# Attention of two neighbouring chunks as one unit, with their second key blocks in one block of 128 partitions

**Trace summary.** The page is one execution under the profiler, slowest core; times in us unless marked ns, Lnnn a source line. Parts: engine busy times, 40 slices in busy tenths (PEclk is TensorE's granted clock), DMA queues, the critical chain, the costliest instruction groups (busy, mean ns, idle before and its releaser), DMA issues.

```text
span 1121.9 us, 21253 instructions; the slowest of 8 cores (1113.3 to 1121.9 us)
## 1 busy us (share of the span) xinstructions
PE 1069.4 (95%) x7194; PEld 602.2 (54%) x7250; DVE 582.9 (52%) x1170; ACT 456.3 (41%) x1052; POOL 388.1 (35%) x408
## 2 busy tenths in 40 slices
PE   3999999999999999999999999999999997879996
PEld 1554444444555565444466666666666665634442
DVE  0321567666978833766631232223232355479996
ACT  1321455666555521222231232332232334657774
POOL 2220111121332232000016554545554567126564
PEclk9999999999999999999999999999999998989998
DMA  9995650455950569334628988998677799694633
GB/s 144 164 162 77 111 77 12 66 78 75 147 72 10 76 191 138 151 151 151 131 50 117 136 114 116 117 106 112 87 92 100 92 118 115 94 261 117 202 150 123
DMA packets 126856, 129.09 MB, mean 115 GB/s; under 512 B 55039, under 2 KB 119423, under 8 KB 121887
## 3 DMA queue, kind: packets, MB, share of 16 engines
q0 software_dynamic: 66784, 70.26, 47.9%
q1 hardware_dynamic: 59965, 57.46, 18.9%
HBM read 169.39 MB, written 24.99 MB: 173 GB/s over the span
## 4 chain that ended last, share of the span: by engine, by line
PE 89%; DMA 4%; issue 2%; DVE 2%; ACT 1%; SPq 1%; POOL 1%; DVEq 0%; ACTq 0%; POOLq 0%
PE psA L685 28%; PE pC L799 11%; PE pa L817 10%; PE pb L817 10%; PE pg L817 10%; PE pE L932 9%; PE pc L830 3%; DMA xb<-xcat 2%; PE pS L703 2%; PE pOD L721 2%; SPq L588 1%; DMA cw<-cwin 1%; PE psQ L763 1%; ACT zt L1093 1%; PE pT L782 1%
## 5 line engine op out<-in xcount | busy, mean ns | idle before, releaser
L685 PE MATMUL psA<-W,B 128*128 128x512 bf16 x865 | 201.3, 383 | 11.6 <-DMA W<-wina 7.2
L1514 POOL TENSOR_TENSOR E<-cmask,wp 128x640 bf16<-128x640 bf16 x128 | 163.1, 1294 | 77.0 <-PE pc L830 76.3
L685 PEld LDWEIGHTS psA<-W,B 128*128 128x128 bf16 x896 | 84.4, 99 | 111.8 <-issue 20.5
L817 PE MATMUL pa<-x1T,cw 128*128 128x368 bf16 (+1 forms) x768 | 128.0, 319 | 0.6 <-DMA cw<-cwin 0.3
L817 PE MATMUL pb<-x1T,cw 128*128 128x368 bf16 (+1 forms) x768 | 127.9, 318 | 0.0
L685 PE MATMUL psA<-B,W 128*128 128x368 bf16 x768 | 125.9, 319 | 0.0
L817 PE MATMUL pg<-x1T,cw 128*128 128x368 bf16 (+1 forms) x720 | 119.4, 318 | 0.0
L1288 DVE SCALAR_TENSOR_TENSOR S<-pc,consts_sb,S 128x140 f32<-128x140 f32 x128 | 40.5, 358 | 122.9 <-ACT sq L1043 122.4
L817 PEld LDWEIGHTS pb<-x1T,cw 128*128 128x128 bf16 x768 | 73.9, 97 | 43.6
L685 PEld LDWEIGHTS psA<-B,W 128*128 128x128 bf16 x768 | 72.2, 98 | 46.9 <-issue 6.3
L817 PEld LDWEIGHTS pa<-x1T,cw 128*128 128x128 bf16 x768 | 73.6, 97 | 43.9 <-issue 0.9
(11 more groups left out here) (182 smaller groups left out, 1541.1 us busy)
## 6 DMA issues: line engine op xcount, KB each, us to landing
W<-wina POOLq DMA_DIRECT2D x20, 1024.0 KB, 17.2
cw<-cwin POOLq DMA_DIRECT2D x13, 1536.0 KB, 20.1
x32c<-xcat SPq DMA_DIRECT2D x9, 1024.0 KB, 6.1
x1s<-x32c SPq DMA_DIRECT2D x9, 1024.0 KB, 3.8
x32e<-x1s SPq DMA_DIRECT2D x8, 1024.0 KB, 7.0
y_p<-x32e SPq DMA_DIRECT2D x7, 1024.0 KB, 3.9
xb<-xcat POOLq DMA_DIRECT2D x10, 512.0 KB, 26.7
Up<-Ust SPq DMA_DIRECT2D x128, 36.0 KB, 4.0
```

Of the source, the lines that this page charges most:

```text
L685: ins = pe.matmul(psA[c % 2][:, 0:cols], lhsT=lhsT(kk), rhs=rhs(kk), start=(kk == 0), stop=(kk == 15))
L817: ins = pe.matmul(phases(p[it % 2], n), lhsT=W[:, kk % 4 * 128:kk % 4 * 128 + 128], rhs=x1T[:, kk, :, t0:t0 + n], start=(kk == 0), stop=(k ...
L1514: pool.tensor_tensor(out=E4[k % NE][:], in0=cmask[:].unsqueeze(1).unsqueeze(3).broadcast_to([128, 5, 16, 8]), in1=wp[ct % 3][:, k % 8, :]. ...
```

**Timings so far.**

| | us |
|---|---|
| time, median of 3 runs | 1125.6 |
| the profiled execution's own time | 1122.94 |
| its span on the slowest core | 1121.9 |
| busy: TensorE, its weight loads | 1069.4, 602.2 |
| busy: VectorE, ScalarE, GpSimd | 582.9, 456.3, 388.1 |
| attention, first score to last division (from the trace) | 119.6 to 399.6 |

**Computes.**

```
# prompt: 8192 frames, nc = 128 chunks; kb, vb hold 3 chunks (192 keys) per chunk of queries
s = einsum('bcqkgd,bclkd->bckgql', qb, kb) * scale          # 64 queries x 4 heads of a group, 192 keys
s = where(key_chunk >= 0, s, -inf)
m = max(max(s), sink);  p = exp(s - m)
p = p / (sum(p) + exp(sink - m))
o = einsum('bckgql,bclkd->bcqkgd', p, vb)
y = (o * silu(g)) @ w_out
# sample: 16 frames of a running stream, 128 cached keys and its 16 new ones
```

**Modification.** Sixteen of a head pair's 17 prompt chunks are joined into eight units of two chunks; the last chunk and the two sample streams stay units of one. The second blocks of a unit of two, 64 keys each, now share one block of 128 partitions (chunk n's keys on the partitions from 64n), as products of a quarter of the array in place of half of it. The exponentials of the two second blocks of both heads are one instruction of 512 columns. A step that makes the scores of a unit of two makes no values; they come in the next step, and the two divisions are spread over two steps. The products of the values are ordered by numerators and denominators, and within them by first and second blocks, the heads in turn. A wait for the first head's second blocks stands before those of the second head. In kmB, the mask of the second blocks, an even chunk's upper 64 partitions are no longer masked (where that key chunk is a valid one): they hold the keys of the odd chunk of the unit.

```
--- before.py
+++ after.py
@@ -74,6 +74,16 @@
     return items
 
 
+def attn_units():
+
+    units = []
+    for jj in range(4):
+        k = 19 * jj
+        units += [(k + 2 * i, k + 2 * i + 1) for i in range(8)]
+        units += [(k + 16,), (k + 17,), (k + 18,)]
+    return units
+
+
 def stage_a():
 
 
@@ -82,8 +92,9 @@
 
 
     ev, pending, done, settled = [], [], {}, {}
-    num = {"c": 0, "t": 0, "r": 0, "f": 0, "e": 0, "m": 0, "ns": 0, "nv": 0}
-    items = attn_items()
+    num = {"c": 0, "t": 0, "r": 0, "f": 0, "e": 0, "m": 0, "ns": 0, "nv": 0, "nd": 0}
+    items, units = attn_items(), attn_units()
+    later = []
 
     def flush(n):
         batch = pending[:n]
@@ -112,25 +123,28 @@
         num["c"] += 1
         num["m"] += 1
 
-    def ready(k):
-        kind, _, _, j, jj, _, _ = items[k]
-        return k < len(items) and ("q", jj, j // 2 if kind == "p" else 9) in settled
-
-    def score():
-        ev.append(("score", num["ns"]))
-        num["ns"] += 1
+    def ready(u):
+        kind, _, _, j, jj, _, _ = items[units[u][0]]
+        return ("q", jj, j // 2 if kind == "p" else 9) in settled
+
+    def divide(k, queries):
+        ev.append(("div", k, queries and k % 2 == 1))
+        num["nd"] += 1
 
     def attend(queries):
-        k = num["nv"]
-        if k == len(items) or not ready(k):
-            return
-        if num["ns"] == 0:
-            score()
-            return
-        if num["ns"] == k + 1 < len(items) and ready(k + 1):
-            score()
-        ev.append(("value", k, queries and k % 2 == 1))
-        num["nv"] += 1
+        if later:
+            divide(later.pop(), queries)
+        made, scored = num["ns"], False
+        if made < len(units) and made <= num["nv"] + 1 and ready(made):
+            ev.append(("score", made))
+            num["ns"] += 1
+            scored = True
+        u = num["nv"]
+        if u < made and not (scored and len(units[u]) == 2):
+            ev.append(("value", u))
+            num["nv"] += 1
+            divide(units[u][0], queries)
+            later.extend(units[u][1:])
 
     for i in range(2):
         ev.append(("x", i))
@@ -170,9 +184,9 @@
             if pending:
                 flush(min(2, len(pending)))
             attend(False)
-        assert num["nv"] >= min(19 * (j + 2), len(items))
+        assert num["nd"] >= min(19 * (j + 2), len(items))
         ev.append(("end", 6 + j))
-    assert num["nv"] == len(items)
+    assert num["nd"] == len(items)
     return ev, done
 
 
@@ -267,9 +281,9 @@
     p = px
     P1, P2, ck16 = [], [], []
     for i in range(2):
-        t, p = sb("P1_%d" % i, [128, 512], BF, p)
+        t, p = sb("P1_%d" % i, [128, 2, 2, 256], BF, p)
         P1.append(t)
-        t, p = sb("P2_%d" % i, [128, 512], BF, p)
+        t, p = sb("P2_%d" % i, [128, 2, 256], BF, p)
         P2.append(t)
         t, p = sb("ck16_%d" % i, [128, 512], BF, p)
         ck16.append(t)
@@ -460,7 +474,7 @@
     rot1_dve, rot_dve, q16_pool = sem("rot1_dve"), sem("rot_dve"), sem("q16_pool")
     qT_pe, qT_dve = sem("qT_pe"), sem("qT_dve")
 
-    S_pe, P_act, PV_pe = sem("S_pe"), sem("P_act"), sem("PV_pe")
+    S_pe, S2_pe, P_act, PV_pe = sem("S_pe"), sem("S2_pe"), sem("P_act"), sem("PV_pe")
     den_dve, rcp_dve, ln_act, rcp_act, og_dve, gated_pool = (
         sem(x) for x in ("den_dve", "rcp_dve", "ln_act", "rcp_act", "og_dve", "gated_pool"))
 
@@ -486,6 +500,7 @@
     EV, EVAC = stage_a()
     ITEMS = attn_items()
     NI = len(ITEMS)
+    UNITS = attn_units()
     FLUSH_OF = {p[3]: e[1] for e in EV if e[0] == "flush" for p in e[3] if p[0] != "c"}
     N_EVAC = sum(len(e[3]) for e in EV if e[0] == "flush")
 
@@ -686,43 +701,70 @@
             if k1 == 16:
                 ins.then_inc(proj_pe, 1)
 
-        def scores(k):
-            kind, i1, i2, j, jj, nq, qc0 = ITEMS[k]
+        def scores(u):
+            kind, _, _, j, jj, nq, _ = ITEMS[UNITS[u][0]]
+            pair = len(UNITS[u]) == 2
             pe.wait_ge(qT_dve, EVAC["q", jj, j // 2 if kind == "p" else 9])
+            if u >= 1:
+                pe.wait_ge(P_act, 3 * u)
             for h in range(2):
-                u = 2 * k + h
                 hs_ = slice(h * 64, (h + 1) * 64)
-                if u >= 3:
-                    pe.wait_ge(P_act, u - 2)
-                for blk in range(2):
-                    if kind == "s" and blk == 0:
-                        keys = KTc[hs_, jj, i1, :]
-                    else:
-                        it = i2 if blk else i1
-                        keys = KT[hs_, jj, it * 128:(it + 1) * 128]
-                    ins = pe.matmul(pS[u % 3][:, 256 * blk:256 * blk + 4 * nq].rearrange("p (g q) -> p g q", g=4), lhsT=keys,
-                                    rhs=B2[hs_, jj * 4:(jj + 1) * 4, qc0:qc0 + nq], start=True, stop=True)
+
+                def product(out, keys, qc0):
+                    return pe.matmul(out.rearrange("p (g q) -> p g q", g=4), lhsT=keys,
+                                     rhs=B2[hs_, jj * 4:(jj + 1) * 4, qc0:qc0 + nq], start=True, stop=True)
+
+                def second_blocks():
+                    for n, k in enumerate(UNITS[u]):
+                        _, _, i2, _, _, _, qc0 = ITEMS[k]
+                        if pair:
+                            rows = slice(64 * n, 64 * n + 64)
+                            keys = KT[hs_, jj, i2 * 128 + 64 * n:i2 * 128 + 64 * n + 64]
+                            ins = product(pS[2][rows, 256 * h:256 * h + 256], keys, qc0)
+                        else:
+                            ins = product(pS[h][:, 256:256 + 4 * nq], KT[hs_, jj, i2 * 128:(i2 + 1) * 128], qc0)
+                    return ins
+
+                if h == 0:
+                    second_blocks().then_inc(S2_pe, 1)
+                for n, k in enumerate(UNITS[u]):
+                    _, i1, _, _, _, _, qc0 = ITEMS[k]
+                    keys = KTc[hs_, jj, i1, :] if kind == "s" else KT[hs_, jj, i1 * 128:(i1 + 1) * 128]
+                    ins = product(pS[h][:, 256 * n:256 * n + 4 * nq], keys, qc0)
+                if h == 1:
+                    pe.wait_ge(S2_pe, u + 1)
+                    ins = second_blocks()
                 ins.then_inc(S_pe, 1)
 
-        def values(k):
-            kind, i1, i2, _, jj, nq, qc0 = ITEMS[k]
-            n4 = 4 * nq
-            pe.wait_ge(P_act, 2 * k + 2)
-            if k == 0:
+        def values(u):
+            k0, jj, n4 = UNITS[u][0], ITEMS[UNITS[u][0]][4], 4 * ITEMS[UNITS[u][0]][5]
+            pair = len(UNITS[u]) == 2
+            pe.wait_ge(P_act, 3 * u + 3)
+            if k0 == 0:
                 pe.wait_ge(proj_act, 20)
                 pe.wait_ge(v_ld, 32)
-            if k >= 2:
-                pe.wait_ge(og_dve, k - 1)
-            for h in range(2):
-                hs_ = slice(h * 64, (h + 1) * 64)
-                cs_ = slice(jj * 128 + h * 64, jj * 128 + (h + 1) * 64)
-                v1 = Vc[:, i1, cs_] if kind == "s" else V[:, i1, cs_]
-                p1, p2 = P1[k % 2][:, h * n4:(h + 1) * n4], P2[k % 2][:, h * n4:(h + 1) * n4]
-                pe.matmul(pOD[k % 2][hs_, 0:n4], lhsT=v1, rhs=p1, start=True, stop=False)
-                pe.matmul(pOD[k % 2][hs_, 0:n4], lhsT=V[:, i2, cs_], rhs=p2, start=False, stop=True)
-                pe.matmul(pOD[k % 2][hs_, 256:256 + n4], lhsT=onesb[:, 0:64], rhs=p1, start=True, stop=False)
-                ins = pe.matmul(pOD[k % 2][hs_, 256:256 + n4], lhsT=onesb[:, 0:64], rhs=p2, start=False, stop=True)
-            ins.then_inc(PV_pe, 1)
+            if UNITS[u][-1] >= 2:
+                pe.wait_ge(og_dve, UNITS[u][-1] - 1)
+            p1, p2 = P1[u % 2], P2[u % 2]
+            for c0, denominators in ((0, False), (256, True)):
+                for n, k in enumerate(UNITS[u]):
+                    kind, i1, _, _, _, _, _ = ITEMS[k]
+                    for h in range(2):
+                        hs_ = slice(h * 64, (h + 1) * 64)
+                        cs_ = slice(jj * 128 + h * 64, jj * 128 + (h + 1) * 64)
+                        v1 = Vc[:, i1, cs_] if kind == "s" else V[:, i1, cs_]
+                        pe.matmul(pOD[k % 2][hs_, c0:c0 + n4], lhsT=onesb[:, 0:64] if denominators else v1,
+                                  rhs=p1[:, h, n, 0:n4], start=True, stop=False)
+                for n, k in enumerate(UNITS[u]):
+                    _, _, i2, _, _, _, _ = ITEMS[k]
+                    rows = slice(64 * n, 64 * n + 64) if pair else slice(0, 128)
+                    for h in range(2):
+                        hs_ = slice(h * 64, (h + 1) * 64)
+                        cs_ = slice(jj * 128 + h * 64, jj * 128 + (h + 1) * 64)
+                        ins = pe.matmul(pOD[k % 2][hs_, c0:c0 + n4], lhsT=onesb[rows, 0:64] if denominators else V[rows, i2, cs_],
+                                        rhs=p2[rows, h, 0:n4] if pair else p1[:, h, 1, 0:n4], start=False, stop=True)
+                    if denominators:
+                        ins.then_inc(PV_pe, 1)
 
         blk = 0
```

(35 more changed lines are left out.)

**Forecast.** TensorE was taken to bound the attention stage; savings of 0.32 and 0.24 us (0.56) less 0.40 for shape changes gave 0.16 us a pair, times 32 pairs 5 us: 1120 us forecast, range 1108 to 1137.

**Outcome.** Run time went up by 3.5%.

The kernel after took 1162.99 us against 1124.67 us before: ratio 1.0349, 95% interval 1.0336 to 1.0361. The forecast was 1120 us.

The account below looks back on a forecast made before the run.

Parts of the forecast that it names:

- only TensorE's own time counts: Attention stage: TensorE, busy for 98.5 to 100%, sets the time; VectorE at 67 and 83% and ScalarE at 60 and 53% do not.
- nine slots in place of twelve: Score and value products of a pair of chunks: small products run four at a time, 3 + 6 slots, 0.32 us less.
- a gap of 0.12 us twice: Between scores and values: 0.33 us less two slots; it goes twice a pair, 0.24 us saved.
- five changes of shape: Tile shape changes inside a step, two in scores, three in values: 0.6 us a pair at most, taken as 0.4.
- The way to the slower side that I had named: Small products not at once, 0.20 us per shape change: about 0.5 us lost a pair, 1141 us; over 2% slower 0.04.
- ScalarE's saving: Exponentials for a pair of chunks: five in place of eight of 459 to 465 ns, claimed to lie off the path.
- later stages are unchanged: After the attention stage: nothing changes, so most of the 5 us gain should last.

**Why the prediction was wrong.**

The kernel became 39 us slower (1162.99 us against 1123.74, ratio 1.035), where 1120 us was forecast. The main cause is a new wait: TensorE's value products now wait for VectorE's division. In the stage of attention TensorE waited 0 us for it before and 25.6 us after, and with two of these waits its clock fell to the lower level for a few us. Of the 41.1 us between the two profiles, 29.6 lie outside the attention's own products (the 25.6 of waiting, and low clock), and 11.5 are dearer products.

**That only TensorE's own time counts, since it is busy for 98.5 to 100% and VectorE and ScalarE for 53 to 83%.** This is the step that failed: it put the wait for VectorE at nothing. The busy shares were right but say nothing of when a result is there. There are two output buffers, one for each item in turn. Before, an item's products took the buffer whose division had been queued two steps earlier. With a pair's values in one step both buffers must be free at once, and the second of them is divided only in the step right before, behind the queries' rotation and copies: in one such step it ended at 156.07 us, and TensorE had been idle for 1.82 us. The diff shows this in the wait for the division of the item before the pair (`UNITS[u][-1] - 1`) together with `later`, and I read neither as a cost. Three runs show it. With the second division queued right behind the first, and nothing else changed, the kernel took 1139.3 us against 1118.8, a ratio of 1.018 in place of 1.035, and TensorE's wait for the division was 5.5 us in place of 25.6. With the 1.75 us reciprocals replaced by copies, which leaves those divisions out, the ratio was 1.017 and the wait 7.2 us; the same copies in the kernel before changed nothing (ratio 0.999). About half of the loss stays in both runs: the dearer products, some 10 us, what is left of the waits and, in the first, two short stretches of low clock. More than two output buffers, which should take the wait away as well, were not tried.

**That a slot, the time of products running side by side, is 0.11 us, and small products run four at a time, so that a pair needs nine slots in place of twelve, 0.32 us less.** The size was wrong by one slot. The values are as I had them: four products of 64 x 64 take 0.23 us with the change of shape behind them (from 146.91 to 147.14 us), one slot and one change. But the diff puts the first head's two small score products ahead of the larger ones and the second head's two behind them, so they run two at a time, in a slot and a change of 0.22 us (142.07 to 142.29) and again in 0.23 us (142.62 to 142.85). A pair needs ten slots, and 0.22 us is saved.

**That parting scores and values saves a gap of 0.12 us twice.** This agrees with the times: twelve slots and four changes of shape are 1.80 us before, where a pair took 1.78. No run tests it by itself.

**That five changes of shape inside a pair's two steps cost 0.4 us.** Too small. Each costs the full 0.12 us: with the value products grouped by shape, which takes two changes away, a pair's values took 0.90 us in place of 1.15. So five are 0.60 us. The Trainium skill, "TensorEngine Tiling (Array Packing)", Key Properties, says that changing the tiling mode drains TensorE; the gap of 0.20 to 0.21 us in the weight loads at many of these changes agrees. A run with the values item by item, which has eight changes in a pair's values in place of four, had no waits for the division at all and still took 1150.9 us against 1119.0.

Together 0.60 - 0.24 - 0.22 is a loss of 0.14 us a pair, where I had forecast a gain of 0.16. The rows say the same: a pair takes 0.78 + 1.15 = 1.93 us against 1.78, and ten slots and seven changes are 1.94. The way to the slower side that I had named, products that don't run at once and 0.20 us for each change, gave 1141 us; it had the products dearer than they are, and it lacked the wait for VectorE too.

**A term was missing: the wait inside the scores.** The second head's second blocks wait until the first head's are done. In a pair this costs nothing that the rows show, as four slots and three changes, 0.80 us, already are its 0.78. But a unit of one chunk or stream has less work in between. Its scores change no shape and took 0.63 us where 0.33 was usual, with an idle time ahead of the last product:

```profile
187.54 0.11 PEld L714 LDWEIGHTS pS<-B,KT 64*128 64x128 bf16 x3
187.94 0.09 PEld L714 LDWEIGHTS pS<-B,KT 64*128 64x128 bf16 x1 [0.29 <-issue]
```

This comes with a new order of the same products, and no run parts the two. The Trainium skill, "TensorEngine Tiling (Array Packing)", Gotcha 1: PSUM Pressure, says that different row tiles cannot access one PSUM bank at the same time. Both heads' second blocks of a pair share a bank here, and no run here shows whether they would collide without the wait.

The products' sum is then: 32 pairs at 0.15 us, 4.8 us; twelve units of one, 0.30 us each in the scores by my estimate, 3.6 us; together 8.4 of the 9.7 us by which the products had grown in the run with the copies, where hardly any wait disturbs them. I had forecast 5 us of gain.

**That ScalarE's saving is off the path.** Right: TensorE waited for no exponential in this stage before, ScalarE's busy time fell from 456.3 to 428.5 us, and nothing came back.

**That later stages are unchanged.** Right: from the first to the last of the attention's products it took 277.9 us before and 319.0 after, 41.1 more, and the profiled span grew by 41.1.

**What to carry to other kernels.**

Where a change makes two pieces of work in one step that were made in two, count the buffers of its outputs and ask, for each, in which step the reader of the last contents is queued: the slack of a step is worth more than the slots saved, and a busy share of 60% doesn't say that it is there. Order matmuls so that those of one tile shape stand together; here a change of shape (0.12 us) cost as much as a slot of 256 columns (0.11 us), and packing half of the products four ways saved two slots while it brought more changes. When products are to run side by side, look whether the order in the program puts them next to each other. When an experiment takes a wait away, add up what its own edit costs on the bounding engine before writing the number expected of it.

**What the runs showed of the hardware.**

- A change of TensorE's tile shape costs about 0.12 us at the full clock, beside a slot of 256 columns of 0.11 us. Between 128x64 and 64x64 it is measured directly (a pair's values in 1.15 us with four changes, 0.90 with two); with 64x128 and 128x128 it fits the sums (0.33 us for two slots and a change, 0.78 for four slots and three).
- Four 64x64 products, on the four quarters of the array, share one slot (0.23 us with the change behind them, from 146.91 to 147.14 us).
- An idle time of 1.82 us on TensorE was followed by 4 us with a granted clock of 0.74 in the mean, weight loads 0.42 us apart; around idle times of 1.53 and 1.97 us the clock stayed at 1.00. Over the stage the clock's loss was some 5.1 us: 0.34 x 5 + 0.31 x 11, by the stretches from 157 to 162 and from 305 to 316 us, whose clocks were 0.66 and 0.69, with 1.00 elsewhere.
